# In the down stage's odd units, two roundings of input forms go ahead of a copy on ScalarE

## The chip, the cores and the metric

The kernel runs on one core of one Trainium2 chip. The metric is the device time of one execution in microseconds; the median of three runs of the kernel before is 1602.56 us (1601.45 to 1603.82). The profile is one further execution, seen by the hardware profiler.

## What is computed

A decoder block on a 1024 x 1024 float32 input: two gated token mixers, then a squared-ReLU MLP, then a norm. Only the MLP's second product matters here:

```python
h = _rms_norm(x, norm_mlp_g[l])
x = x + jnp.square(jax.nn.relu(h @ w_up[l])) @ w_down[l]
return _rms_norm(x, norm_final_g)
```

with `w_up` 1024 x 4096 and `w_down` 4096 x 1024. The stage that multiplies by `w_down` is called the down stage.

## The kernel before

Large products are made in float32 precision out of matmuls on rounded operands: each operand is split into a rounded part ("hi") and the residue that the rounding leaves ("lo"), and hi x hi, hi x lo and lo x hi are accumulated. On top of this, 2 x 2 blocks are multiplied with seven products instead of eight, after the operands have been combined into seven forms. The products are called P1 to P7.

The down stage has 32 units, n = 16 to 47. Four units in a row make a chunk c (two hidden blocks, that is a part of the inner dimension); within it the units go over the rows and columns of the output. One product of a unit is six matmuls (two inner blocks, three hi/lo combinations), a unit is 42. Weight forms ("a") are made once for two units, input forms ("dn_b", seven for a chunk) once for four.

TensorE goes by the order written out in `block_products` (line 69). For step n of the down stage it is P1(n), P7(n-1), P3(n-1), P6(n), P4(n-1), P2(n), P5(n). All products have line 1483 in the profile. The waits are in `product` (line 1441): P6 and P2 of a unit wait for the copy of its P1; P7 and P3 for the copy of its P6; P4(n-1) waits for the addition "22" of unit n-1 (`c22_ok`), since it writes the bank that this addition reads; P1(n+1) waits for the addition "21" of unit n-1.

ScalarE, loop from line 2047, does for each unit: `copy_s1` (line 1913, copy at 1921), which copies the unit's first product P1 from its PSUM bank to the bank of P2 and waits for P1(n) and for the addition "11" of the unit before; `dn_hi` (line 1959, cast at 1961), which rounds one input form of the next chunk, 128 x 1024, and waits only for that form's load; `form_hi` (line 1900, cast at 1911), which rounds the next weight forms, in odd units; `copy_s2` (line 1923, copy at 1933), the copy of P6. Which input forms a unit rounds is said by `dn_forms` (line 165): unit 21, 25, ..., 41 rounds P1, P6, P2; unit 22, 26, ... P5; unit 23, 27, ..., 43 P7 and P4; unit 24, 28, ... P3. Unit 19 (called late) rounds its forms at its end; units 45 and 47 have none.

VectorE, loop from line 2748, does in odd units: `dn_lo` (line 2667) of the first two forms, which is the residue and waits for the cast; the addition "22" of unit n-1 (`dn_add`, line 2672: `keep` += a PSUM bank), `form_lo` (line 2490), "12", `form_lo`, "21", the third `dn_lo` if there is one, and "11" of unit n. In even units: `form_lo`, four sums of weight blocks (line 2461) with the additions "22", "12", "21" of unit n-1 between them, `dn_lo` of the unit's form, "11" of unit n. The additions, the sums and `dn_lo` all go through one helper and have line 2329.

SyncE issues every load in one written order. The seven input forms of the next chunk (`load_form`, line 777, issued at 791) come in one burst at the first unit of a chunk, P1 first, then P6, P2, P5, P7, P4, P3. The weight blocks (`load_unit`, line 966, issued at 775) come in odd units: two (`spare`) once the weight residues of the unit pair are done, one when P1 of the odd unit is done, the last when its P2 is done.

Of the kernel before, what the change touches and what calls it, by code (L numbers as in the profile page):

```python
# [62 lines left out]
UP = 16  # L63
# [63 lines left out]
def form_of(n):  # L127

    return n if n < UP else UP + (n - UP) // 2
# [30 lines left out]
def final_events(n):  # L160

    return [i for i, (q, what) in enumerate(FINAL) if n == (q if what == "11" else q + 1)]


def dn_forms(n):

    early = {UP + 2: [(1, P6)], UP + 3: [(1, P2), (1, P5)], UP + 4: [(1, P7), (1, P4), (1, P3)]}
    if n in early:
        return early[n]
    c, pos = divmod(n - UP, 4)  # L170
    c += 1 if pos else 0
    if c < 2 or c > 7:
        return []
    return [(c, j) for j in ((P3,), (P1, P6, P2), (P5,), (P7, P4))[pos]]
# [116 lines left out]
def build(nc, x, g_attn, w_in, b_forget, w_branch, w_out, g_mlp, w_up, w_down, g_final, rope, f_rows, r_rows, x_mid, hidden, sg, out):  # L291
# [8 lines left out]
    with ExitStack() as ctx:  # L300
# [202 lines left out]
        def bank_a(q):  # L503
            return ps_bank(q % 2)
# [4 lines left out]
        def bank_b(q):  # L509
            return ps_bank(6 + q % 2 if q < UP else 6)  # L510
# [1009 lines left out]
        def _(act):  # L1520
# [379 lines left out]
            def form_hi(q, b):  # L1900

                if b == 0:
                    act.wait_ge(a_in[q % 4], 64 * (q // 4 + 1 + (NG // 2 if q % 4 < 2 else 0)))
                else:
                    act.wait_ge(a_sum, 4 * NG + 4 * q + (0, 3, 4)[b])
                if q >= 2:
                    act.wait_ge(done, last_use(q - 2, (P2, P5, P3)[b]))
                elif q == 1:
                    act.wait_ge(w_used, CH_OUT + (KC - 1 if b == 0 else KC))
                src = third_raw(q) if b == 2 else a_raw_t[q % 2][b]  # L1910
                act.copy(a_hi_t[q % 2][b][:], src[:]).then_inc(a_hi, 1)  # L1911

            def copy_s1(q):
                act.wait_ge(done, PRODUCT[q, P1])
                if q < 2:
                    act.wait_ge(hf_lo, H_FORM["t13", 0])
                elif q <= UP:
                    act.wait_ge(r11_ok, q - 1)
                else:
                    act.wait_ge(c11_ok, q - UP + 2)  # L1920
                act.copy(s1[q] if q < 2 else bank_b(q), bank_a(q)).then_inc(s1_ok, 1)  # L1921

            def copy_s2(q):
                act.wait_ge(done, PRODUCT[q, P6])
                if q < 2:
                    act.wait_ge(hf_lo, (H_FORM["t13", 2], H_FORM["t4b", 0])[q])
                elif q < UP:
                    act.wait_ge(c12_ok, NG + q - 1)
                elif q == UP:
                    act.wait_ge(r11_ok, UP)  # L1930
                else:
                    act.wait_ge(c12_ok, NG + q)
                act.copy(s2[q % 2] if q < UP else bank_e(q), bank_a(q)).then_inc(s2_ok, 1)
# [25 lines left out]
            def dn_hi(c, j):  # L1959
                act.wait_ge(tile_in[j], 16 * (c + 2))  # L1960
                act.copy(dn_b[j][:, c % 2, 0, :, :], dn_raw[j][:, c % 2, 1, :, :]).then_inc(b_hi, 1)  # L1961
# [76 lines left out]
            def final_square(i):  # L2038
                q, what = FINAL[i]
                act.wait_ge({"11": c11_ok, "12": fin12, "21": c21_ok, "22": fin22}[what],  # L2040
                            {"11": q - UP + 3, "12": q - NB + 5, "21": q + 1, "22": q - NB + 5}[what])
                if i == 0:
                    act.wait_ge(done, PRODUCT[NB - 5, P1])
                after(act, facc, i - 3)
                act.activation(f_sq[:, i % 4, :], dn_out(q, what), ACT.Square).then_inc(fsq, 1)  # L2045

            for n in range(UP + 2, NB):
                forms = dn_forms(n)
                copy_s1(n)
                if n % 2:  # L2050
                    late = n == UP + 3
                    for x in () if late else forms[:2]:
                        dn_hi(*x)
                    if form_of(n) + 1 < N_FORM:
                        form_hi(form_of(n) + 1, 0)
                        form_hi(form_of(n) + 1, 1)
                    for x in () if late else forms[2:]:
                        dn_hi(*x)
                    copy_s2(n)
                    if form_of(n) + 1 < N_FORM:  # L2060
                        form_hi(form_of(n) + 1, 2)
                    for x in forms if late else ():
                        dn_hi(*x)
                else:
                    for x in forms:
                        dn_hi(*x)
                    copy_s2(n)
                for i in final_events(n):
                    final_square(i)
# [788 lines left out]
```

## Time and profile before

| | us |
|---|---|
| median of three runs | 1602.56 |
| lowest, highest run | 1601.45, 1603.82 |
| span of the profiled execution | 1599.8 |
| TensorE matmuls busy | 1515.6 |
| VectorE busy | 1097.0 |
| ScalarE busy | 785.9 |

The span is the time from the first to the last instruction in the profiled execution; the runs' time also holds what lies around it. TensorE's busy time is overlapped and modelled, so its gaps and the distance between its instructions tell more than its share. Times in the rows are microseconds from the start of the span.

### The profile page before, as it was taken

Reading aid. Unit: us, or ns where it says so; the run is one execution under the profiler, and the core shown is the slowest. Engines: PE = TensorE matmul, PEld = TensorE weight load, DVE = VectorE, ACT = ScalarE, POOL = GpSimd, SP = SyncE. Lnnn points to the kernel's source line nnn. Section 1 sums busy time; section 2 is a strip of 40 time slices with the busy share of each in tenths; the row PEclk is TensorE's granted clock in tenths of the full one; section 3 lists DMA queues with packets and bytes.
Section 4 is the critical chain, followed back from the end, with each engine's and each line's share of the span. In section 5 each row is a group of like instructions: output and inputs, shape, how many; then the busy total and the mean of one; then the engine's idle time right before and its main releaser. Section 6 shows DMA issues by size and latency. Waiting matters only on the chain. (4 is left out here: it accounts for less than half of the span.)

```text
span 1599.8 us, 20832 instructions
## 1 busy us (share of the span) xinstructions
PE 1515.6 (95%) x7364; PEld 1241.0 (78%) x7364; DVE 1097.0 (69%) x1747; ACT 785.9 (49%) x1438; POOL 9.5 (1%) x24
## 2 busy tenths in 40 slices
PE   6999999998999998999999989999999899999997
PEld 5787777776777877788888878888888677777776
DVE  4677777755656666944575676666666787777776
ACT  5566666653666665534224454433334444444442
POOL 1000000000000000000000000000000000000001
PEclk9999999999999999999999999999999999999999
DMA  5321111011022111342655323444445674444402
GB/s 184 93 66 28 41 53 41 27 40 27 14 67 66 28 40 32 107 125 93 195 173 158 92 93 126 164 161 162 155 155 171 238 261 145 145 145 145 145 27 106
DMA packets 168277, 173.40 MB, mean 108 GB/s; under 512 B 7848, under 2 KB 127720, under 8 KB 167792
## 3 DMA queue, kind: packets, MB, share of 16 engines
q1 hardware_dynamic: 168176, 172.07, 33.5%
q8 instruction: 61, 1.00, 0.3%
q14 instruction: 40, 0.33, 0.1%
HBM read 125.84 MB, written 46.20 MB: 108 GB/s over the span
## 5 line engine op out<-in xcount | busy, mean ns | idle before, releaser
L1131 PE MATMUL ps<-hspl,wsp 128*128 128x512 f32 x1536 | 423.2, 408 | 8.8 <-ACT tmp L1572 5.0
L1131 PEld LDWEIGHTS ps<-hspl,wsp 128*128 128x128 f32 x1536 | 265.2, 190 | 55.5 <-ACT tmp L1572 7.3
L1483 PE MATMUL ps<-dn_b,a_hi 128*128 128x512 f32 x896 | 280.1, 394 | 18.2 <-DVE keep L2329 12.4
L1483 PEld LDWEIGHTS ps<-dn_b,a_hi 128*128 128x128 f32 x896 | 168.3, 190 | 60.5 <-issue 22.5
L1483 PE MATMUL ps<-dn_b,a_lo 128*128 128x512 f32 x448 | 175.9, 393 | 0.0
L2329 DVE TENSOR_TENSOR keep<-keep,ps 128x512 f32<-128x512 f32 (+1 forms) x144 | 101.3, 712 | 42.3 <-PE ps L1483 23.9
L1483 PE MATMUL ps<-up_b,a_hi 128*128 128x512 f32 x384 | 118.4, 390 | 1.1 <-DVE up_b L2329 1.1
L2202 DVE TENSOR_TENSOR work<-ps,work 128x128 fp32r<-128x128 f32 (+3 forms) x144 | 59.0, 419 | 65.7 <-ACT work L1650 63.5
L1945 ACT ACTIVATE keep<-keep 128x512 f32<-128x512 f32 x64 | 40.5, 633 | 125.8 <-DVE keep L2631 41.9
L1483 PEld LDWEIGHTS ps<-dn_b,a_lo 128*128 128x128 f32 x448 | 84.8, 189 | 17.9
L1185 PE MATMUL ps<-ident,tmp 128*128 128x128 f32 x428 | 74.8, 276 | 21.2 <-issue 8.0
L2329 DVE TENSOR_TENSOR dn_b<-dn_raw,dn_b 128x1024 fp32r<-128x1024 f32 x56 | 67.1, 1220 | 39.9 <-ACT dn_b L1961 39.9
L1185 PEld LDWEIGHTS ps<-ident,tmp 128*128 128x128 f32 x428 | 52.1, 140 | 48.8 <-issue 27.0
L2495 DVE TENSOR_TENSOR a_lo<-a_raw,a_hi 128x1024 fp32r<-128x1024 f32 (+1 forms) x66 | 81.3, 1234 | 11.0 <-ACT a_hi L1911 10.9
L1921 ACT COPY ps<-ps 128x512 f32<-128x512 f32 x46 | 26.3, 571 | 120.6 <-PE ps L1483 119.1
L1483 PEld LDWEIGHTS ps<-up_b,a_hi 128*128 128x128 f32 x384 | 71.9, 188 | 16.3 <-DVE up_b L2329 1.5
L1640 ACT ACTIVATE tmp<-ps,fox_stat 128x128 f32<-128x128 f32 (+3 forms) x64 | 47.5, 742 | 72.5 <-DVE fox_stat L2195 72.5
L1483 PE MATMUL ps<-up_t4b,a_hi 128*128 128x512 f32 x256 | 80.1, 395 | 2.0 <-issue 2.0
L1483 PE MATMUL ps<-up_t,a_hi 128*128 128x512 f32 x256 | 78.9, 390 | 0.0
L1640 ACT ACTIVATE tmp<-ps,dil_stat 128x128 f32<-128x128 f32 (+1 forms) x96 | 40.0, 416 | 73.9 <-DVE dil_stat L2195 73.7
L1483 PE MATMUL ps<-up_b,a_lo 128*128 128x512 f32 x192 | 74.7, 389 | 0.0
L1206 PEld LDWEIGHTS ps<-work 128*128 128x128 f32 x456 | 68.2, 190 | 7.2 <-DVE work L2202 1.6
(242 smaller groups left out, 2824.9 us busy)
## 6 DMA issues: line engine op xcount, KB each, us to landing
hidden<-keep SPq DMA_DIRECT2D x112, 256.0 KB, 2.2
dn_raw<-hidden SPq DMA_DIRECT2D x56, 512.0 KB, 6.3
raw<-in_w_in SPq DMA_DIRECT2D x35, 512.0 KB, 3.8
a_raw<-in_w_up SPq DMA_DIRECT2D x36, 256.0 KB, 3.1
sgl<-sg SPq DMA_DIRECT2D x8, 1024.0 KB, 5.0
a_raw<-in_w_down SPq DMA_DIRECT2D x32, 256.0 KB, 3.0
spare<-in_w_down SPq DMA_DIRECT2D x32, 256.0 KB, 4.3
spare<-in_w_up SPq DMA_DIRECT2D x28, 256.0 KB, 3.2
```

Of the source, the lines that this page charges most:

```text
L1131: ins = pe.matmul(psp(u, g), wsp[c % 2][:, wp, k * P:(k + 1) * P], hspl[:, mp, k, cols], start=(n == 0), stop=(n == 23), skip_group_check= ...
L1185: ins = pe.transpose(PS[2][:, (u % 2) * HALF + (k - a) * P:(u % 2) * HALF + (k - a + 1) * P], probs(G)[:, k * P:(k + 1) * P], ident[:])
L1206: ins = pe.matmul(o[:, cols], v_nat[:, j, 2 * (b % 2):2 * (b % 2) + 2, :].rearrange("p a d -> p (a d)"), moving, start=(part == 0 and (n = ...
L1483: ins = pe.matmul(o, a_part(n, j, wp, k), b_block(n, j, mp, k), start=(first and k == 0 and m == 0), stop=(k == ks - 1 and m == 2), skip_g ...
L1640: act.activation(probs(G)[:, 0:n * P], psc[G % 2][:, 0:n * P], ACT.Exp, bias=stat(G, 0), scale=-1.0, accum_out=stat(G, 1)).then_inc(exp_do ...
L1921: act.copy(s1[q] if q < 2 else bank_b(q), bank_a(q)).then_inc(s1_ok, 1)
L1945: act.activation(u, u, ACT.Square).then_inc(signal, 1)
L2202: dve.tensor_tensor(pt_tiles(G, 1, a, b), PS[2][:, (u % 2) * HALF:(u % 2) * HALF + (b - a) * P].rearrange("p (j c) -> p j c", c=P), pt_til ...
L2329: return dve.tensor_tensor(out, a, b, op)
L2495: dve.tensor_tensor(a_lo_t[q % 2][b][:], src[:], a_hi_t[q % 2][b][:].bitcast(F32), ALU.subtract).then_inc(a_lo, 1)
```

## The change

In the ScalarE loop, in odd units other than unit 19, the first two `dn_hi` of the unit are issued ahead of `copy_s1` rather than behind it. That is units 21 to 43, 12 units with 24 casts. Even units, unit 19 and the units without forms keep their order, and so do all other engines.

```diff
             for n in range(UP + 2, NB):
                 forms = dn_forms(n)
+                late = n == UP + 3
+                if n % 2 and not late:
+                    for x in forms[:2]:
+                        dn_hi(*x)
                 copy_s1(n)
                 if n % 2:
-                    late = n == UP + 3
-                    for x in () if late else forms[:2]:
-                        dn_hi(*x)
                     if form_of(n) + 1 < N_FORM:
                         form_hi(form_of(n) + 1, 0)
                         form_hi(form_of(n) + 1, 1)
```

## Rows read from the trace of the kernel before

**Rows 1.** The page: its span line.
```profile
span 1599.8 us, 20832 instructions
```

**Rows 2.** Busy time by engine, then granted clock (PEclk), DMA share, GB/s, of one stretch.
```profile
1305.00:1535.00 230.00, 222.47 (x969) 180.72 (x968) 179.84 (x214) 104.96 (x123) 0.00 (x0) 1.00 0.40 135
```

**Rows 3.** Who waited for whom, 1305 to 1535: us in total, times, longest.
```profile
DVE dn_b L2329 <- ACT dn_b L1961: 37.4, 12, 3.2
PEld ps L1483 <- issue: 12.2, 12, 1.0
...
PE ps L1483 <- DVE keep L2329: 7.5, 12, 0.6
```

**Rows 4.** Timeline of TensorE: first, second and last of the twelve gaps.
```profile
1310.47 0.70 PE L1483 MATMUL ps<-dn_b,a_hi 128*128 128x512 f32 x2 [0.63 <-DVE keep L2329]
...
1330.39 0.70 PE L1483 MATMUL ps<-dn_b,a_hi 128*128 128x512 f32 x2 [0.63 <-DVE keep L2329]
...
1529.73 0.70 PE L1483 MATMUL ps<-dn_b,a_hi 128*128 128x512 f32 x2 [0.63 <-DVE keep L2329]
```

**Rows 5.** Timeline of TensorE in unit 25: starts of threes, and the gap.
```profile
1344.09 0.61 PE L1483 MATMUL ps<-dn_b,a_hi 128*128 128x512 f32 x2
...
1344.77 0.61 PE L1483 MATMUL ps<-dn_b,a_hi 128*128 128x512 f32 x2
...
1345.45 0.61 PE L1483 MATMUL ps<-dn_b,a_hi 128*128 128x512 f32 x2
...
1348.85 0.61 PE L1483 MATMUL ps<-dn_b,a_hi 128*128 128x512 f32 x2
...
1350.32 0.70 PE L1483 MATMUL ps<-dn_b,a_hi 128*128 128x512 f32 x2 [0.63 <-DVE keep L2329]
```

**Rows 6.** Timeline of ScalarE: unit 21's copy; then units 24 and 25.
```profile
1305.80 0.57 ACT L1921 COPY ps<-ps 128x512 f32<-128x512 f32 x1 [5.63 <-PE ps L1483]
...
1340.21 0.57 ACT L1933 COPY ps<-ps 128x512 f32<-128x512 f32 x1 [2.55 <-PE ps L1483]
1345.65 0.57 ACT L1921 COPY ps<-ps 128x512 f32<-128x512 f32 x1 [4.87 <-PE ps L1483]
1346.13 2.00 ACT L1961 CAST dn_b<-dn_raw 128x1024 fp32r<-128x1024 f32 x2
```

**Rows 7.** Timeline of VectorE: end of unit 24, and unit 25 up to "12"; third weight residue.
```profile
1343.32 0.68 DVE L2329 TENSOR_TENSOR keep<-keep,ps 128x512 f32<-128x512 f32 x1
1347.22 2.36 DVE L2329 TENSOR_TENSOR dn_b<-dn_raw,dn_b 128x1024 fp32r<-128x1024 f32 x2 [3.22 <-ACT dn_b L1961]
1349.49 0.68 DVE L2329 TENSOR_TENSOR keep<-keep,ps 128x512 f32<-128x512 f32 x1
1350.09 1.22 DVE L2495 TENSOR_TENSOR a_lo<-a_raw,a_hi 128x1024 fp32r<-128x1024 f32 x1
1351.23 0.68 DVE L2329 TENSOR_TENSOR keep<-keep,ps 128x512 f32<-128x512 f32 x1
...
1355.30 1.75 DVE L2495 TENSOR_TENSOR a_lo<-spare,a_hi 128x1536 fp32r<-128x1536 f32 x1
```

**Rows 8.** Loads of input forms: those for unit 25, for unit 21, all 56.
```profile
L791 SPq DMA_DIRECT2D dn_raw<-hidden x2: 367/373/379, 1333.9 to 1334.4; - x2
DMA to landing us min/median/max: 3.8/4.5/5.2
...
L791 SPq DMA_DIRECT2D dn_raw<-hidden x2: 534/617/700, 1289.9 to 1290.7; - x2
DMA to landing us min/median/max: 8.4/8.7/9.0
...
DMA to landing us min/median/max: 3.8/6.3/10.1
```

**Rows 9.** Loads by line, 1305 to 1535: count, KB each, median us to landing.
```profile
a_raw<-in_w_down SPq DMA_DIRECT2D x24, 256.0 KB, 2.9
```

**Rows 10.** The chain of waits ahead of the stretch: start, us, what.
```profile
1289.38 7.62 DMA a_raw<-in_w_down
```

## Prediction

> **What bounds the kernel now.** I read the page's first lines, then who waits for whom in the down stage, then TensorE's gaps, then the lists of ScalarE and VectorE around one gap. The clock needs no term: it was granted in full all through the stretch with the twelve odd units that the change touches [rows 1, 2]. The span is 1599.8 us against a median of 1602.56 [rows 1], so some 2.8 us lie around the span; I take them as fixed.
>
> In that stretch TensorE waits for one thing only: 12 times 0.6 us, 7.5 us in all, for VectorE's additions into `keep`; and VectorE waits 12 times, 37.4 us in all, for ScalarE's rounding of `dn_b` [rows 3]. Both counts are those of the odd units 21, 23, ..., 43. The gaps come every 19.93 us from 1310.47 to 1529.73, one for each pair of units [rows 4]. In between, three matmuls take 0.68 us (1344.09, then 1344.77, and so on), so a product of six takes 1.36 and a pair of units, 28 such threes, 19.04 [rows 5]. The loss is thus 19.93 - 19.04 = 0.89 us a pair, which is more than the 0.63 that the trace calls idle: the threes start at 1348.85, then at 1350.32 in place of 1349.53, which is 0.79, and the next start 0.77 and 0.70 later rather than 0.68, which is the other 0.1.
>
> Unit 25 shows the chain. TensorE's slots are P1(25) from 1344.09, P7(24) 1345.45, P3(24) 1346.81, P6(25) 1348.17, P4(24), due at 1349.53, starting at 1350.32 [rows 5]. ScalarE is done with unit 24's copy at 1340.78, waits 4.87 us for P1(25), copies it at 1345.65, and only then rounds two forms from 1346.13 to 1348.13 [rows 6]. VectorE is done with unit 24 at 1344.00, waits 3.22 us for the first rounded form, takes the two residues from 1347.22 to 1349.58 and starts the addition "22" of unit 24 at 1349.49, which ends at 1350.17 [rows 7]. P4(24) writes the bank that this addition reads, and starts 0.15 us after it. So the ordering on ScalarE, not work, holds VectorE, and VectorE holds TensorE.
>
> **The change part by part.** Nothing is added or removed: the same casts, 2.00 us for two, stand ahead of the copy instead of behind it, in 12 odd units. No DMA is issued by ScalarE here, and no queue of SyncE or GpSimd is passed.
>
> *Casts.* They are free to start when ScalarE is done at 1340.78 and their forms have landed. The two forms that unit 25 rounds are issued at 1333.94 and 1334.4 and land 3.8 and 5.2 us later, at 1337.7 and 1339.6 [rows 8]. So they run from 1340.8 to 1342.8, inside the 4.87 us of waiting: cost nothing, cover 2.9 us. In unit 21 the forms are issued at 1289.91 and 1290.7 and land after 8.4 and 9.0, at the latest 1299.7 [rows 8]; the copy there is at 1305.80 after 5.63 us of idleness [rows 6], so ScalarE is free at 1300.17, again later than they. Units 23, 27, ... round the P7 and P4 forms of the same bursts, two units later.
>
> *Copy.* It still starts when P1 is done, 1345.65, and ends at 1346.22; P6(25), which waits for it, starts at 1348.17. If the casts overran, 1.8 us would be left before TensorE saw it.
>
> *Behind it on ScalarE* (next unit's input forms, the third `dn_b` form, the second copy): all move forward by about 1.9 us. Their inputs are in place, as VectorE made the sums in the even unit.
>
> *VectorE.* It takes the two residues as soon as it is free, 1344.00 to 1346.36. The addition "22" then waits for P7(24), whose slot ends at 1346.81; by the copy, which starts 0.20 after P1's slot, that is 1347.0. So it runs to 1347.7, and P4(24) may start at 1347.85 where its slot is at 1349.53: the wait goes with 1.7 us to spare.
>
> *What is late next.* I walked unit 25 and the even unit after it with TensorE's slots undelayed. VectorE's first two weight residues and "12" (pitches 1.14, 0.60 and 1.14 [rows 7]) end by 1350.8; "21" waits for P4(24), slot end 1350.89, and ends near 1351.8, where P1(26), which needs it, is due at 1353.61. The third residue and "11" end by 1353.6, before the copy of unit 26 can start (P1(26), 1355.17). The third weight residue ends near 1355.2. Then the even unit's sums need the weight block that is loaded when P2(25) is done: 1352.25 + 0.2, and these loads land 2.9 us after issue (median of the 24) [rows 9], so 1355.35. The "22" of unit 25 cannot start before P7(25), 1356.5, and P4(25) is due at 1359.05: 1.7 us to spare. The next odd unit begins at 1363.13 with VectorE free at about 1363.0 (1344.00 + 19.04), as now. So nothing comes in the place of the gap.
>
> *Sum.* 12 units x 0.89 = 10.7 us. From below the gain is bounded by the idle time alone, 7.5 us [rows 3], if the refill and the late threes stayed; from above by 12 x 0.9 = 10.8. I take 10.7, as the slots either side of the gap are regular and the even units, which run the same products, show no gap in this stretch. The profiled execution, 1599.8 + 2.8 = 1602.6, becomes **1591.9 us**.
>
> **The rivals.**
>
> *Smaller gain.* Part of each gap is not VectorE's: weight loads also stand idle 12 times, 12.2 us in all, put down to "issue" [rows 3]. If only the idle 7.5 us went, the time is 1595.1. Against it: the 12 idle weight loads are as many as the gaps and are explained by them.
>
> *The edit is hidden.* ScalarE takes its instructions in order, so a cast whose form has not landed now holds the copy, and the copy P6. From [rows 6, 7]: the second cast starts halfway through the two, at 1347.1, and with the old order P4 follows at 1350.32, 3.2 us later. With a second form landing at L after that, P4 starts at L + 3.2 with the old order, and with the new one at about the same: the cast takes some 1.0, the copy 0.57, P6 starts near L + 1.75 and P4 1.36 after it. So the gain shrinks from L = 1346.4 on and is nil at 1347.1, which is 12.7 us after issue; beyond that both orders lose alike. The time would be 1602.6. The longest landing of all 56 is 10.1 [rows 8], which speaks against it. The Trainium skill, page "TensorE: Matmul & The Clock Gate", section "Architectural detail: the array is 16× 32×32, not 1× 128×128", says that ScalarE's queue is strict first-in first-out: by that rule the copy that TensorE needs should not stand behind a cast that waits for a transfer. The trace agrees that the order binds (VectorE waits 3.22 us for casts that stand behind a waiting copy), but shows the forms landed before ScalarE is free, so by the rows the rule costs nothing here.
>
> *Slower.* The weight block of the even units lands late. With VectorE earlier, the two `spare` loads of the next unit, released by the third weight residue, start at about 1355.2 instead of 1357.05 [rows 7], hard on the block that the sums wait for (1355.35). If they crowd it, "22" and P4(25) slip: the point is a landing 5.2 us after issue (the block at 1357.7, sums 0.6, addition and start 0.8, P4 at 1359.05), and each us beyond costs a us in each of the 12 pairs. To lose the 10.7 and 3 more it must land 1.15 us later still, 6.4 us after issue, in all of them: 1605.6. For it: at 1289.38 such a load took 7.62 us behind a burst of forms [rows 10], and a TensorE gap followed. Against it: there, the forms were queued ahead of it; in this stretch the median is 2.9, and the loads named come behind it in the same queue.
>
> **How the numbers follow.** Forecast 0.85, smaller gain 0.07, hidden 0.05, slower 0.03. A measurement of this kernel can tell 0.2%, 3.2 us, from no change; both gains (0.67% and 0.47%) are beyond it. So faster 0.92, same 0.05, slower 0.03. Range: upward to the lower bound of the gain plus the 1.2 us that runs lie above the median, 1596.3; downward by 10.8 and the whole spread of the runs, 2.4, 1589.4.
>
> **What would show it.** VectorE's 37.4 us of waiting for `dn_b` casts gone or near it; the 12 TensorE waits for `keep` gone between 1305 and 1535, with a period of 19.04 us; on ScalarE two casts right after the second copy of the even unit and still an idle time (about 2.9 us) before the copy; the additions "22" of odd units released by TensorE. The gaps before 1305 and after 1535 stay. Wrong would be: a wait of the copy or the casts for `dn_raw` transfers, a gap before P6, or sums that wait over 2 us for weights with a gap before an even unit's P4.

## The result, and the profile after

The changed kernel takes 1587.64 us (median of four runs, 1586.3 to 1588.52) against 1602.17 us for the kernel before on the same chip: ratio 0.9907, 95% interval [0.9893, 0.9921], 14.5 us faster. The forecast was 1591.9 us with a range of 1589.4 to 1596.3. The sign and the mechanism hold; the size does not, and the time lies below the range. The comparison was made twice more, each on a fresh set of runs: 0.9929 [0.9913, 0.9945] and 0.9925 [0.991, 0.9941], some 11.4 us (8.8 to 13.9) and 12.0 us (9.5 to 14.4). So the three comparisons put the gain at 11.4 to 14.5 us. The intervals of the two later ones still hold the forecast's 10.7; that it is too small is shown by the traces below, not by these times.

Who waited for whom in the changed kernel, 1300 to 1525, which holds units 21 to 43 (us in total, times, longest):

```profile
ACT ps L1921 <- PE ps L1483: 72.8, 23, 3.5
...
DVE keep L2330 <- PE ps L1483: 28.6, 46, 0.7
DVE a_raw L2330 <- DMA a_raw<-in_w_down: 6.8, 10, 1.2
ACT ps L1921 <- DVE keep L2330: 3.4, 1, 3.4
...
PE ps L1483 <- DVE keep L2330: 0.2, 1, 0.2
```

Against [rows 3]: VectorE's 37.4 us of waiting for casts are gone, and of TensorE's twelve gaps one is left, of 0.2 us, in unit 21. VectorE's additions (line 2330 now) wait for TensorE instead, which is what a bound by TensorE looks like. One line is new: once, ScalarE's copy waited for an addition of VectorE, not for a product. That line points to the missing part of the forecast.

ScalarE and VectorE in unit 25, and TensorE's two gaps on either side of the edited units, to be laid beside [rows 4, 6, 7]:

```profile
1336.02 0.57 ACT L1933 COPY ps<-ps 128x512 f32<-128x512 f32 x1 [2.54 <-PE ps L1483]
1336.50 2.00 ACT L1961 CAST dn_b<-dn_raw 128x1024 fp32r<-128x1024 f32 x2
1341.46 0.57 ACT L1921 COPY ps<-ps 128x512 f32<-128x512 f32 x1 [2.96 <-PE ps L1483]
```

```profile
1339.12 0.68 DVE L2330 TENSOR_TENSOR keep<-keep,ps 128x512 f32<-128x512 f32 x1
1339.72 2.36 DVE L2330 TENSOR_TENSOR dn_b<-dn_raw,dn_b 128x1024 fp32r<-128x1024 f32 x2
1342.82 0.69 DVE L2330 TENSOR_TENSOR keep<-keep,ps 128x512 f32<-128x512 f32 x1 [0.75 <-PE ps L1483]
```

```profile
1307.17 0.70 PE L1483 MATMUL ps<-dn_b,a_hi 128*128 128x512 f32 x2 [0.19 <-DVE keep L2330]
...
1546.14 0.70 PE L1483 MATMUL ps<-dn_b,a_hi 128*128 128x512 f32 x2 [0.72 <-DVE keep L2330]
```

The casts stand right behind the even unit's second copy, 2.96 us of idleness are left ahead of the copy (2.9 forecast), the residues follow the last addition of the even unit without a wait, and the addition "22" is released by TensorE after 0.75 us (0.7 forecast). Between the two TensorE gaps there is none.

The same gap of unit 47 stands in the kernel before at

```profile
1559.25 0.70 PE L1483 MATMUL ps<-dn_b,a_hi 128*128 128x512 f32 x2 [0.72 <-DVE keep L2329]
```

This gives two stretches that can be compared between all profiles. **The regular stretch**, from P4(20), whose start is the gap in unit 21, to the gap in unit 47: 1559.25 - 1310.47 = 248.78 us before [rows 4], 1546.14 - 1307.17 = 238.97 after. The difference is 9.8 us for the eleven units 23 to 43, 0.89 each, as forecast. **The approach**, from the gap near 1270 that the second copy of an earlier unit ends, up to P4(20): 39.90 us before, 37.09 after. Here one edited unit, 21, was to give 0.89, and the stretch is 2.8 shorter; it also holds a TensorE gap in unit 20, 2.31 us in this profile of the kernel before and none in this one of the changed kernel, so one pair of profiles does not give the price of unit 21.

### The profile page after: what moved, and what is told of

Its sections match the earlier page's. It is cut to its first block and busy times, and to the rows that moved or that the text cites. A ratio compares the mean times of both kernels' runs of the same rounds, so it can differ in the third digit from the quotient of the medians.

```text
span 1586.7 us, 20832 instructions
## 1 busy us (share of the span) xinstructions
PE 1512.3 (95%) x7364; PEld 1241.5 (78%) x7364; DVE 1100.0 (69%) x1747; ACT 786.3 (50%) x1438; POOL 9.6 (1%) x24
## 5 line engine op out<-in xcount | busy, mean ns | idle before, releaser
L1206 PE MATMUL ps<-work 128*128 128x256 f32 (+1 forms) x456 | 69.4, 272 | 1.3 <-DVE work L2203 1.3
```

Source lines behind the costliest of these rows:

```text
L1206: ins = pe.matmul(o[:, cols], v_nat[:, j, 2 * (b % 2):2 * (b % 2) + 2, :].rearrange("p a d -> p (a d)"), moving, start=(part == 0 and (n = ...
```

## The experiments

The theory at the outset: TensorE waits because "22" stands behind residues that wait for casts that stand behind a copy; each such gap costs 0.89 us (**gaps only**). The open question was the rest of the 14.5 us: something in the approach, a cost per gap that is larger in most executions, or variation. The stretches that all profiles gave:

| kernel | unit 21 edited | units 23 to 43 edited | approach, us | regular stretch, us |
|---|---|---|---|---|
| before, three profiles | no | no | 39.90, 38.71, 39.44 | 248.78, 248.84, 250.50 |
| casts ahead from unit 23 | no | yes | 39.22 | 238.95 |
| casts ahead in unit 21 only | yes | no | 36.86 | 248.83 |
| changed kernel, three profiles | yes | yes | 37.09, 37.72, 37.28 | 238.97, 238.96, 239.00 |
| five casts ahead | yes | yes | 37.26 | 239.00 |
| "11" earlier in unit 20 | no | no | 37.55 | 248.90 |

**The two kernels, unchanged, again.**

> The kernel before, unchanged. It gives a second profile of it, which shows what varies from one execution to the next. If the part of the gain that the twelve gaps do not explain is variation ahead of unit 21, this profile has the twelve gaps (7.5 us idle) and either a TensorE gap of about 2.3 us in unit 20 as in the first profile or none; if that gap belongs to the kernel, it is there again. Time against before: ratio 1.000, within 0.2%.

> The changed kernel, unchanged. Theory 'gaps only': 12 x 0.89 = 10.7 us faster than before on average, so that the 14.5 us measured first was partly variation. Theory 'gaps and approach': 13 to 15 us faster again, and the profile again without a long TensorE gap in unit 20. Theory 'gaps and clock': 13 to 15 us faster, and the mean granted clock of the runs higher than that of the kernel before.

Measured: the kernel before against itself 1.000 [0.9984, 1.0017], its 23 runs from 1596.68 to 1607.74; the changed kernel 0.9929, six runs from 1587.49 to 1593.24. The theory "gaps and clock" falls: the mean granted clock of these 23 and six runs is 0.994 in both. The time, 11.4 us with some 2.5 either way, does not tell the other two apart. The spread within one kernel is as large as the gain, which the three runs shown ahead of the prediction (1601.45 to 1603.82) did not tell. It goes with the granted clock: of the 23 runs, the five under 1598 us had 0.996 to 0.997 of it, the two above 1606 us 0.992 and 0.991. The TensorE gap of unit 20 is in the first profile of before (2.31) and not in the second, and in the changed kernel it is the other way round (none, then 2.12): it is variation. It goes with the clock behind the gap of 1.8 us ahead of P1(19), some 17 us earlier. Leaving out the run that moves these additions, seven profiles kept the full clock there and have a gap of 1.28 to 2.31 us in unit 20; in five the clock fell, and the gap in unit 20 is 0.30 us in one of them and absent in four. The gap of unit 21 is not what the first profile showed either. The second profile of before, unit 21:

```profile
1305.56 0.70 PE L1483 MATMUL ps<-dn_b,a_hi 128*128 128x512 f32 x2 [1.98 <-DVE keep L2329]
```

1.98 us idle instead of the 0.63 of [rows 4]. None of the theories had named a longer gap there.

**One part of the change alone.** In the ScalarE loop of the kernel before (`late` is computed ahead of the copy, as in the change):

```diff
+                ahead = n % 2 and not late and n == UP + 5
+                for x in forms[:2] if ahead else ():
+                    dn_hi(*x)
                 copy_s1(n)
...
-                    for x in () if late else forms[:2]:
+                    for x in () if late or ahead else forms[:2]:
```

> The casts go ahead of the copy in unit 21 alone, the first of the twelve. Theory 'gaps only': 0.9 us faster than before, with eleven gaps of 0.63 us left. Theory 'gaps and approach' (2 to 4 us come from unit 20 and 21, where the loads crowd): 3 to 5 us faster. Theory 'each gap costs more than 0.89 us in the typical run': about 1.2 us faster.

Measured: 0.999 [0.9976, 1.0004], 1.6 us, from 0.6 slower to 3.8 faster; the approach takes 36.86 us, the regular stretch 248.83 with its eleven gaps. The time excludes none of the three theories.

The same edit with the other units:

```diff
+                ahead = n % 2 and not late and n > UP + 5
```

> The casts go ahead of the copy in the eleven units 23 to 43, not in 21. Theory 'gaps only': 9.8 us faster than before, one gap left, at unit 21. Theory 'gaps and approach': also 9.8 us, the rest being lost with unit 21. Theory 'each gap costs more than 0.89 us in the typical run': 11/12 of the whole, about 13.3 us.

Measured: 0.9948 [0.9932, 0.9964], 8.3 us; the regular stretch is 238.95, the approach stays at 39.22. (In both kernels a unit that is not edited keeps its two casts behind the copy.) The two timings add up to 9.9 us with intervals of some 2 us each, so the timing does not tell 10.7 from 12.5. The stretches do: eleven units give 9.86 us, whichever else is edited (the 250.50 of the third profile of before left out, see below), so the theory of a larger cost per gap falls; and the approach falls from 39.3 (mean of the four profiles with unit 21 unedited) to 37.2 (mean of the five with it edited), 2.1 us, so unit 21 is worth more than twice the others, though less than the 3 to 5 us of "gaps and approach". The granted clock fell within the approach in three of those four profiles and in one of those five. Taken apart, the approach is 39.28 (39.90, 38.71, 39.22) against 37.09 where it fell, and 39.44 against 37.28 (36.86, 37.72, 37.28, 37.26) where it did not: 2.2 us either way. The waits of unit 21 in the kernel with units 23 to 43 edited, 1303 to 1530:

```profile
ACT ps L1921 <- DVE keep L2332: 5.4, 1, 5.4
PEld ps L1483 <- issue: 2.3, 1, 2.3
PE ps L1483 <- DVE keep L2332: 1.9, 1, 1.9
DVE dn_b L2332 <- ACT dn_b L1961: 1.7, 1, 1.7
```

The copy of unit 21 waited not for P1 but for VectorE's addition "11" of unit 20; behind the copy stood the casts, and for these VectorE waited in turn. VectorE is late there, as its sums in unit 20 wait for a weight block in a burst of loads (1.00 us in this profile, 3.01 in the first one of before), and three residues follow: unit 20 has three input forms (`dn_forms`, line 165), where the later even units have one. So the old order made a loop of two engines: VectorE, ScalarE's copy, casts, VectorE again. The new order cuts it, as the casts no longer wait for the addition.

**The loop in unit 21, without the change.** On VectorE, in the kernel before:

```diff
-                    for x in forms:
-                        dn_lo(*x)
-                    dn_add(n, "11")
+                    split = 2 if n == UP + 4 else len(forms)
+                    for x in forms[:split]:
+                        dn_lo(*x)
+                    dn_add(n, "11")
+                    for x in forms[split:]:
+                        dn_lo(*x)
```

> The kernel before; only in unit 20 VectorE makes the addition '11' after two of its three residues instead of after all. Theory 'in unit 21 the copy waits for that addition, not for P1, and the casts stand behind the copy': the copy of unit 21 is released by TensorE, the gap in unit 21 is 0.6 to 0.9 us instead of the 0.63 to 1.98 of the kernel before, and the stretch from the gap of P6 ahead of the approach (about 1269) to P4(20) takes 38.0 to 38.7 us instead of 38.7 to 39.9. Rival 'the loads alone bound the approach': the stretch stays at 38.7 to 39.9 and the gap in unit 21 as it was. The other eleven gaps stay in both; the time falls by less than 1.5 us.

Measured: the approach takes 37.55 us, less than any profile of the kernel before and 0.3 more than the mean with casts ahead, and the gap in unit 21 is 0.52 us:

```profile
1306.90 0.70 PE L1483 MATMUL ps<-dn_b,a_hi 128*128 128x512 f32 x2 [0.52 <-DVE keep L2329]
1326.86 0.70 PE L1483 MATMUL ps<-dn_b,a_hi 128*128 128x512 f32 x2 [0.63 <-DVE keep L2329]
```

One detail was wrong: the copy was still released by VectorE (it waited 4.23 us), just sooner. The gain is larger than I expected of it, as the third residue now also fills VectorE's wait for the casts: 0.52 us are left of it, against 1.65 to 1.93 in the profiles of before. The rival, that the loads alone bound the approach, falls for unit 21. The time, 0.9974 [0.9962, 0.9986], is no evidence of size: the kernel before itself came out at 0.9982 in that comparison (below).

**VectorE's order instead of ScalarE's.** In the kernel before:

```diff
-                    for x in () if late else forms[:2]:
-                        dn_lo(*x)
                     dn_add(n - 1, "22")
+                    for x in () if late else forms[:2]:
+                        dn_lo(*x)
```

> The kernel before with ScalarE's order left as it was; on VectorE, in odd units from 21 on, the addition '22' goes ahead of the two residues. Theory 'TensorE waits because 22 stands behind residues that wait for casts': the gaps go as well, 248.8 us from the gap in unit 21 to the one in unit 47 become about 239.0 and the time falls by 10 to 12 us, although VectorE still waits 1 to 3 us for casts in each odd unit. By the working from unit 25, addition '21' then ends 0.05 us before P1 of the next unit is due, so up to 0.2 us a pair may come back. Rival 'the order on ScalarE itself costs (the copy ahead of the casts)': no gain.

Measured: 0.9939 [0.9924, 0.9955], 9.8 us faster, a little under the 10 to 12 expected. All gaps of the odd units are gone, that of unit 21 too; VectorE, in unit 25:

```profile
1340.59 0.68 DVE L2329 TENSOR_TENSOR keep<-keep,ps 128x512 f32<-128x512 f32 x1
1344.29 0.69 DVE L2329 TENSOR_TENSOR keep<-keep,ps 128x512 f32<-128x512 f32 x1 [3.02 <-PE ps L1483]
1344.90 2.35 DVE L2329 TENSOR_TENSOR dn_b<-dn_raw,dn_b 128x1024 fp32r<-128x1024 f32 x2
```

VectorE idles as before (3.02 us here, 3.22 in [rows 7]), but ahead of the addition, and TensorE does not stop. The residues then follow without a wait for the casts, where 1 to 3 us of waiting had been expected. The approach and the regular stretch together take 278.96 us, against 276.06 to 276.68 in the changed kernel and 287.55 to 289.94 in the kernel before. So the cause is the place of "22" behind the residues, and ScalarE's order matters only through it. Of the 2.6 us lost against the changed kernel (mean 276.3), some 1.1 are the tighter addition "21": a pair takes 19.13 us (copies of units 25 and 27 at 1342.93 and 1362.07), 0.1 over 19.04, and twelve times a weight load, that of P1(26) at 1350.84, stands idle for 0.2 us and starts 0.1 us after this addition ends. The rest fits the clock, which fell behind TensorE's gap of 2.12 us in unit 20 (us, then busy time of PE, PEld, DVE, ACT, POOL, granted clock, DMA share, GB/s):

```profile
1298.00:1304.00 6.00, 6.00 (x21) 4.75 (x20) 5.96 (x8) 0.57 (x1) 0.00 (x0) 0.72 0.94 338
```

A mean of 0.72 over 6 us is 1.7 us of full clock lost, while TensorE had no idle time left to hide it in.

**How much cover there is.** In the changed kernel, the moved casts are made several times, each waiting for the last:

```diff
-            def dn_hi(c, j):
+            def dn_hi(c, j, again=0):
...
+                for _ in range(again):
+                    link(act.copy(dn_b[j][:, c % 2, 0, :, :], dn_raw[j][:, c % 2, 1, :, :]))
                 act.copy(dn_b[j][:, c % 2, 0, :, :], dn_raw[j][:, c % 2, 1, :, :]).then_inc(b_hi, 1)
...
-                    for x in forms[:2]:
-                        dn_hi(*x)
+                    for i, x in enumerate(forms[:2]):
+                        dn_hi(*x, again=1 + i)
```

> The changed kernel, where the first moved cast is made twice and the second three times, five casts in a row ahead of the copy, each waiting for the last (1.05 us and some 0.1 each, 5.7 in all, so until 1346.5 on the scale of unit 25, where the copy would have started at 1345.65). Theory 'cover of 2.9 us by idleness and 1.8 us more before TensorE sees the copy': hidden; the period of a pair stays 19.04 us and the time that of the changed kernel, 11 to 13 us below before. Rival 'the copy's start counts': 0.9 us a unit, 10 us slower than the changed kernel.

Measured: 0.9921 [0.9907, 0.9935], the regular stretch 239.00: hidden in full. ScalarE in unit 25, where the copy has no wait left and starts behind the last cast:

```profile
1336.19 1.05 ACT L1962 CAST dn_b<-dn_raw 128x1024 fp32r<-128x1024 f32 x1
1337.28 1.06 ACT L1963 CAST dn_b<-dn_raw 128x1024 fp32r<-128x1024 f32 x1
1338.24 2.13 ACT L1962 CAST dn_b<-dn_raw 128x1024 fp32r<-128x1024 f32 x2
1340.40 1.06 ACT L1963 CAST dn_b<-dn_raw 128x1024 fp32r<-128x1024 f32 x1
1341.36 0.58 ACT L1921 COPY ps<-ps 128x512 f32<-128x512 f32 x1
```

With `again=2 + i`, seven casts:

> The same with three and four casts, seven in a row (7.9 us, until 1348.7 on the scale of unit 25). Theory of the cover: the last cast should end by 1347.45 for '22' and the copy start by 1347.45 for P6, so 1.2 us late in each of 12 units: some 15 us slower than the changed kernel and 2 to 4 us slower than before, with gaps of that size ahead of P6 or P4. Rival 'VectorE's slack covers it': as the changed kernel.

Measured: 0.9979 [0.9965, 0.9994], 3.4 us faster than before, 8 to 12 slower than the changed kernel by its three comparisons. The gaps are back, in another place, ahead of P6 and released by the copy:

```profile
1345.14 0.70 PE L1483 MATMUL ps<-dn_b,a_hi 128*128 128x512 f32 x2 [0.43 <-ACT ps L1921]
1364.92 0.70 PE L1483 MATMUL ps<-dn_b,a_hi 128*128 128x512 f32 x2 [0.43 <-ACT ps L1921]
```

The period is 19.78 us, 0.74 over 19.04. The sign against before was forecast wrong, by the size of a cast in a row: five take 5.27 us (1336.19 to 1341.46), 1.05 each in place of 1.13, so seven take 7.4 us (here 1337.07 to 1344.50) and end, on the scale of unit 25, at 1348.2, not 1348.7. That is 0.75 beyond the limit of 1347.45, and 0.74 was lost. So the limit, 2.9 us of idleness and 1.8 more, was right within 0.1 us.

**Additions ahead of the sums.** In the changed kernel, on VectorE, "12" and "21" go ahead of the sums in unit 18, and "22" in unit 20:

```diff
                     form_lo(u - 1, 2)
+                    if n == UP + 2:
+                        dn_add(n - 1, "12")
+                        dn_add(n - 1, "21")
+                    if n == UP + 4:
+                        dn_add(n - 1, "22")
                     if more:
                         sums(u, (1,))
```

(their later places are left out for these two units)

> The changed kernel, and on VectorE the additions '12' and '21' ahead of the sums in unit 18, and '22' ahead of the sums in unit 20 (there the sums wait for a weight block). Theory 'the approach varies because additions stand behind sums that wait for a load': the TensorE gap of 1.8 us ahead of P1(19) and that of 0 to 2.3 us ahead of P4(19) go; 1 to 4 us faster than the changed kernel, less what the gap in unit 21 grows because the same loads bound VectorE there. Rival 'the loads bound the approach whatever the order': within 1 us of the changed kernel.

Measured: 0.9927 [0.9911, 0.9944], no better than the changed kernel. The two gaps go, but others stand in their place, 2.08 us at 1300.07, 0.39 at 1303.43 and 0.52 at 1306.94, and the approach takes 37.12 us, as in the changed kernel (37.09 to 37.72). VectorE still waits 2.50 us for a weight block in unit 20. Here the rival's forecast came: apart from the loop in unit 21, moving the additions only moves the wait. That the loads bound the approach fits this one run and is not shown further. None of the kernels beats the changed one beyond the noise.

**Both kernels a third time.**

> The kernel before once more, for a third profile of the approach: 38.7 to 39.9 us from the gap at about 1269 to P4(20), 248.8 from there to the gap in unit 47. Ratio 1.000 within 0.2%.

> The changed kernel once more. The trace account (eleven units of 0.895 us and 2.05 in unit 20 to 21) says 11.9 us faster than before, ratio 0.9926; the approach takes 36.9 to 37.7 us and the stretch after it 238.96. If the 14.5 us of the first comparison hold, the ratio is 0.991 and some 2.6 us stay unexplained.

Measured: the kernel before against itself 0.9982 [0.9971, 0.9993], the changed kernel 0.9925 [0.991, 0.9941], 12.0 us, where the account from the traces had said 11.9. Both stretches of the changed kernel are as expected (37.28 and 239.00). That of before has an approach of 39.44 with unit 21's copy released by VectorE again, and a regular stretch of 250.50, 1.7 us longer than expected. TensorE behind the gap of unit 21 in that profile, and the clock there (columns as above):

```profile
1308.67 0.87 PE L1483 MATMUL ps<-dn_b,a_hi 128*128 128x512 f32 x2 [1.94 <-DVE keep L2329]
...
1309.76 1.05 PE L1483 MATMUL ps<-dn_b,a_hi 128*128 128x512 f32 x2
...
1311.04 1.06 PE L1483 MATMUL ps<-dn_b,a_hi 128*128 128x512 f32 x2
```

```profile
1310.00:1315.00 5.00, 5.00 (x18) 3.97 (x18) 4.85 (x6) 1.96 (x2) 0.00 (x0) 0.75 0.12 40
```

After 1.94 us of idleness the clock fell to its lower level (1.2 instead of 2.4 GHz) for some 3 us: threes start 1.28 us apart instead of 0.68. It cost 1.7 us (250.50 against 248.8). In the other profiles of before the same gap (0.63 and 1.98) had no such sequel, so this is a cost that the long gap of unit 21 brings in some executions only.

The clock also tells why the first profile of before, the one that the prediction was read from, is the odd one in unit 21. There it fell behind the gap of 2.31 us in unit 20. The clock, and VectorE's "11" of unit 20, in that profile:

```profile
1298.00:1304.00 6.00, 5.55 (x17) 4.47 (x18) 5.96 (x9) 0.57 (x1) 0.00 (x0) 0.72 1.02 365
```

```profile
1304.76 0.68 DVE L2329 TENSOR_TENSOR keep<-keep,ps 128x512 f32<-128x512 f32 x1
```

"11" and the copy in the third profile, where the clock stayed up until 1308:

```profile
1303.22 0.68 DVE L2329 TENSOR_TENSOR keep<-keep,ps 128x512 f32<-128x512 f32 x1
...
1304.00 0.57 ACT L1921 COPY ps<-ps 128x512 f32<-128x512 f32 x1 [5.36 <-DVE keep L2329]
```

When P1 alone would have released the copy follows from unit 25, where P1 starts 5.60 us ahead of the start of the gap (1344.09 and 1349.69) and the copy 1.56 us after P1 [rows 5, 6]. Counted back so from the gap of unit 21, an estimate, that is 1302.69 in the third profile; the copy started at 1304.00, 0.09 us after "11" ended. In the first profile TensorE was late with its clock, and the same count gives 1305.80, where the copy did start [rows 6], 0.36 us after "11" had ended at 1305.44. So there P1 did release it. TensorE reached P4(20) late as well, so its gap there was only 0.63 us. The approach was no shorter for it, 39.90 us against 39.44. In the second profile the count gives 1299.54 and the copy started at 1300.89, 0.09 us after "11" ended; the trace names TensorE there, but by the same count that was the end of the next product, P7(20), near 1300.9, and the copy waited for "11".

## Why the prediction was wrong, by its own steps

*What bounds the kernel, and the chain in unit 25*: right. Taking away either link, the casts behind the copy or "22" behind the residues, takes the gaps away.

*0.89 us a gap*: right for the eleven units 23 to 43. The regular stretch shrank by 9.8 to 9.9 us in every kernel that has the casts ahead there, which is 0.89 to 0.90 each, the refill included; the rival of a smaller gain (7.5 us) falls.

*Casts, copy and VectorE's slack*: right. 2.96 us of idleness against 2.9, "22" released by TensorE after 0.75 against 0.7. The rival in which a late form holds the copy did not come: in the stretch no cast waits for a transfer. With seven casts the copy does wait behind them, and TensorE for the copy, 0.74 us a pair. That is the strict first-in first-out order of ScalarE's queue that the Trainium skill states (page "TensorE: Matmul & The Clock Gate", section "Architectural detail: the array is 16× 32×32, not 1× 128×128"); the trace agrees with it.

*The slower rival*: its mechanism is there in small. The sums wait 6.8 us in all for weight blocks, 1.2 at the longest, where it would have cost from a block 2.3 us later than the median on; no gap came of it.

*The sum, 12 units x 0.89*: here it failed. Unit 21 is not like the eleven others, and its term was mis-sized: 0.89 put down, 2.1 to 2.2 measured (approach 39.3 to 37.2, means of four and five profiles). The step that failed is "In unit 21 ... the copy there is at 1305.80 after 5.63 us of idleness": I took the copy there to be bound by P1, as in the other units, since the trace names TensorE [rows 6]. For that one execution the name is right, by 0.36 us, and by the times above because the clock had fallen in unit 20. In the other two profiles of before and in the kernel edited from unit 23 on, the copy starts 0.1 us after VectorE's "11" ends, some 1.3 us after P1 would have released it, and the wait then runs through the copy and the casts back to VectorE, with a TensorE gap of 1.94 to 1.98 us. That the profile showed 0.63 in unit 21, like the other eleven, was chance. The wait on "11" stood in the code, as the copy's second condition, and was given no price.

*The clock needs no term*: right for the stretch from 1305 on in the profile that was read, not for every execution. In the third profile of before, the clock fell behind the long gap of unit 21 and cost 1.7 us more, and in the first it had fallen just ahead of the stretch.

*The account now*: with 11 x 0.895 + 2.1 it is 11.9 us; with the slow-clock stretch that follows the long gap in some executions, the two stretches together fall from 288.7 to 276.3 (means of three profiles each), 12.4 us.

*The range*: it took 2.4 us for the variation, from three runs. The same kernel gave 1596.68 to 1607.74 in 23 runs, and a ratio of 0.9982 against itself in one comparison. That leaves 11.9 to 12.4 us of account against 14.5 us in the first comparison and 11.4 and 12.0 in the others. Two of the changed kernel's four runs in the first comparison had a granted clock of 0.997 (1586.3 and 1586.81 us), the other two 0.993 and 0.994 (1588.52 and 1588.48), so part of the first comparison's other 2 us may be the clock of these few runs. Whether all of it is such variation is not settled; no run here points to a further part of the change.

## What to carry to other kernels

When a cast or copy stands on an in-order engine behind an instruction that waits, list every condition of that instruction, not only the one that the trace names as last in one execution: the price is set by whichever comes last, and that can change from one execution to the next (here P1 by 0.36 us in one profile, "11" by 1.3 us in the next two, with gaps of 0.63, 1.98 and 1.94 us behind them). A second profile is worth taking. A repeated pattern may be priced by one period, but its first and last instances, next to a stage of another kind, need a price of their own. And cover can be measured directly: lengthen the hidden work until it shows, as five casts (hidden) and seven (0.74 us a pair) did.

## What the runs showed of the hardware

Behind a TensorE gap of about 2 us the granted clock fell to its lower level in some executions and not in others. 1.94 us did it in the third profile of the kernel before (threes of matmuls 1.28 us apart for some 3 us, 1.7 us lost); 1.98 us in the second did not, nor 1.94 us in the kernel edited from unit 23 on. 1.80 us did it in the changed kernel's first profile (mean granted clock 0.72 from 1280 to 1286), 1.83 us in its second did not. The gaps of 0.63 us never did in the three profiles of the kernel before. What such a stretch costs depends on what comes behind it: in the regular stretch 1.7 us, while in the approach of the changed kernel the profile with it (37.09 us) is no longer than those without (37.28 and 37.72), as the gap in unit 20 is gone in return. I had also not expected one unchanged kernel to spread over 11 us.
